# First attention on Trainium2: scores one unit further ahead on TensorE, bound and exponentials first in the turns of VectorE and ScalarE

### Which function is being tuned?

```python
def gqa_sweep(q, k, v):
    ...
        s = jnp.einsum('bqhgd,bkhd->bhgqk', qi, k).astype(jnp.float32) * scale
        p = jax.nn.softmax(s, axis=-1).astype(v.dtype)
        return jnp.einsum('bhgqk,bkhd->bqhgd', p, v)

def window_sink_attention(q, k, v, kc, vc, sink):
    ...
    p = jax.nn.softmax(jnp.concatenate([s_loc, s_ctx, sink_col], axis=-1), axis=-1).astype(v.dtype)
    o = (jnp.einsum('bnhgqk,bnkhd->bnqhgd', p[..., :3 * BLK], vw)
         + jnp.einsum('bnhgqc,bchd->bnqhgd', p[..., 3 * BLK:-1], vc))
# and the same two for the context tokens as queries, with the context as keys
```

### What was edited?

TensorE issues the scores of unit 0 ahead of the loop, and in turn a those of unit a+1 in place of unit a. ScalarE does the exponentials of unit a first in turn a, ahead of copying out unit a-2 and scaling unit a-1, and waits for the transposes of unit a-2 ahead of them. VectorE computes the bound of unit a first in turn a, ahead of copying out unit a-2 and scaling unit a-1. `mod_raw` and `mod_tile` keep their places at the ends of their turns. Amount and kind of work are the same.

```diff
@@ TensorE, attend_ab
+                scores(0)
                 for a in range(n + 2):
-                    if a < n:
-                        scores(a)
+                    if a + 1 < n:
+                        scores(a + 1)
                     if 1 <= a <= n:
                         probs_T(a - 1)
@@ ScalarE, attend_ab
                 for a in range(n + 2):
+                    if a < n:
+                        u = units[a]
+                        act.wait_ge(sem("nb_ready"), w.next("nb_ready"))
+                        if a >= 2:
+                            act.wait_ge(sem("pT_done"), a - 1)
+                        for c in range(2):
+                            ins = act.activation(PR[:, a % 2, c, 0:u.nk], PS[:, 2 * (a % 2) + c, 0:u.nk], ACT.Exp,
+                                                 bias=nb[:, a % 2, c:c + 1], scale=u.scale, accum_out=sm[:, a % 2, c:c + 1])
+                        if u.sinks is not None:
+                            ins = act.activation(es[:, a % 2, :], sn[:, a % 2, :], ACT.Exp)
+                        ins.then_inc(sem("exp_done"), 1)
                     if a >= 2:
                         b = a - 2
                         act.wait_ge(sem("pT_done"), w.next("pT_done"))
...
                         act.activation(PR[:, b % 2, 1, 0:units[b].nk], PR[:, b % 2, 1, 0:units[b].nk], ACT.Copy,
                                        scale=ri[:, b % 2, 1:2]).then_inc(sem("pn_act"), 1)
-                    if a < n:
...
-                        (the same exponentials, without the wait for pT_done)
                     if a in MOD_IN[0]:
                         mod_raw(MOD_IN[0][a])
@@ VectorE, attend_ab
                 for a in range(n + 3):
+                    if a < n:
+                        bound(units[a], a % 2)
                     if 2 <= a <= n + 1:
                         b = a - 2
...
                         dve.tensor_scalar(PR[:, p, 0, 0:u.nk], PR[:, p, 0, 0:u.nk], ri[:, p, 0:1], None, ALU.mult).then_inc(sem("pn_dve"), 1)
-                    if a < n:
-                        bound(units[a], a % 2)
```

### Where does the old version spend its time?

One profiled execution on the slowest core, in us unless ns is written; L12 is line 12 of the kernel. 1 busy time (PEld: TensorE's weight loads), 2 busy tenths in 40 slices (PEclk: granted clock), 3 DMA queues, 4 the chain that ended last, 5 costly groups with the idle time before them and its releaser, 6 DMA issues.

```text
span 2221.3 us, 30340 instructions
## 1 busy us (share of the span) xinstructions
PE 1914.1 (86%) x11975; PEld 1131.1 (51%) x11975; DVE 717.3 (32%) x1814; ACT 390.0 (18%) x865; POOL 20.9 (1%) x39
## 2 busy tenths in 40 slices
PE   6977897999999997699867998888886977789995
PEld 3434445666666663344434655444453754466652
DVE  2766645111111101761655111101113376431121
ACT  2125521000000001311431000000002122201111
POOL 0000000000000001000000000000000000000000
PEclk7989997999999999899988999999998998899998
DMA  9524404899999999812635999999999536379994
GB/s 295 209 77 118 152 1 154 340 426 429 424 427 427 426 429 357 292 66 76 228 114 192 399 428 425 429 426 426 428 426 335 186 114 266 128 298 424 423 423 176
DMA packets 134559, 656.32 MB, mean 295 GB/s; under 512 B 17624, under 2 KB 23231, under 8 KB 88926
## 3 DMA queue, kind: packets, MB, share of 16 engines
q1 hardware_dynamic: 115088, 621.95, 69.6%
q10 hardware_dynamic: 17102, 25.13, 3.1%
q0 software_dynamic: 2304, 8.39, 1.1%
HBM read 629.22 MB, written 26.21 MB: 295 GB/s over the span
## 4 chain that ended last, share of the span: by engine, by line
PE 54%; DMA 29%; DVE 12%; ACT 3%; issue 2%; SPq 0%; POOL 0%; DVEq 0%; ACTq 0%; POOLq 0%
DMA ring<-in_w_dram 23%; PE PS L1082 9%; PE PS L848 8%; PE PS L1128 6%; PE PS L1058 6%; PE PS L1026 5%; PE PS L1090 4%; DMA ring<-in_w_up_e_dram 3%; PE PS L759 2%; PE PS L1136 2%; PE PS L1229 1%; PE PS L977 1%; DMA ybuf<-V 1%; DVE mx L1813 1%; PE PS L956 1%
## 5 line engine op out<-in xcount | busy, mean ns | idle before, releaser
L1082 PE MATMUL PS<-ring,WK 128*64 128x256 f32 x3968 | 448.7, 381 | 39.3 <-DMA ring<-in_w_dram 36.5
L1082 PEld LDWEIGHTS PS<-ring,WK 128*64 128x64 f32 x3968 | 276.7, 137 | 194.5 <-DMA ring<-in_w_dram 54.5
L2148 DVE TENSOR_TENSOR WK<-PS,WK 128x256 f32<-128x256 f32 x80 | 34.0, 424 | 803.3 <-PE PS L1082 656.9
L1058 PE MATMUL PS<-WK,QT 128*128 128x128 f32 x2048 | 248.3, 282 | 8.3 <-DVE WK L2111 8.3
L1058 PEld LDWEIGHTS PS<-WK,QT 128*128 128x128 f32 x2048 | 239.1, 196 | 26.0 <-issue 17.3
L1128 PE MATMUL PS<-ring,WK 128*64 128x512 f32 x1008 | 229.4, 597 | 22.5 <-DMA ring<-in_w_dram 22.5
L848 PE MATMUL PS<-ring,HT 128*128 128x512 f32 x512 | 223.7, 592 | 0.0
L1331 ACT ACTIVATE V<-PS 128x512 f32<-128x512 f32 (+3 forms) x120 | 76.6, 639 | 831.6 <-PE PS L1128 628.9
L848 PEld LDWEIGHTS PS<-ring,HT 128*128 128x128 f32 x512 | 95.4, 190 | 111.0 <-issue 111.0
L1128 PEld LDWEIGHTS PS<-ring,WK 128*64 128x64 f32 x1008 | 68.4, 137 | 142.2 <-issue 107.7
L2137 DVE COPY WK<-PS 128x1024 f32<-128x1024 f32 x48 | 58.8, 1224 | 199.4 <-PE PS L1058 199.4
(11 more groups left out here) (304 smaller groups left out, 1717.7 us busy)
## 6 DMA issues: line engine op xcount, KB each, us to landing
ring<-in_w_dram SPq DMA_DIRECT2D x187, 2048.0 KB, 24.0
ring<-in_w_mod_dram SPq DMA_DIRECT2D x24, 2048.0 KB, 8.9
ring<-in_w_gate_e_dram SPq DMA_DIRECT2D x30, 1024.0 KB, 14.0
ring<-in_w_up_e_dram SPq DMA_DIRECT2D x30, 1024.0 KB, 16.7
ring<-in_w_down_e_dram SPq DMA_DIRECT2D x15, 2048.0 KB, 19.1
ring<-in_w_ada_dram SPq DMA_DIRECT2D x12, 2048.0 KB, 10.7
ybuf<-V ACTq DMA_DIRECT2D x126, 128.0 KB, 7.5
ring<-in_w_in_c_dram SPq DMA_DIRECT2D x6, 2048.0 KB, 19.2
```

The source lines that it names most:

```text
L1058: ins = pe.matmul(PS[:, B_T + k // 4, (k % 4) * P:(k % 4) * P + P], lhsT=Q4[:, t, k * P:(k + 1) * P], rhs=PICK[:, t, :], start=(t == 0), s ...
L1082: ins = pe.matmul(PS[64 * h:64 * h + 64, B_H1 + g, 0:256], lhsT=XT[:, k, 64 * par:64 * par + 64], rhs=wv[:, k, 256 * h:256 * h + 256], sta ...
```

### How long did it take before?

| | |
|---|---|
| median of 3 runs | 2223.6 us (2223.03 to 2228.3) |
| the profiled execution: time, span, mean granted TensorE clock | 2223.15 us, 2221.3 us, 0.944 |
| TensorE, VectorE, ScalarE busy | 86%, 32%, 18% of the span |
| chain that ended last | TensorE 54%, DMA 29%, VectorE 12%, ScalarE 3%, issue 2% |
| first attention in the trace | about 143.3 us (first scores) to 277 us |
| TensorE busy in 200 to 240 us | 30.68 us of 40 |

### What happened to the run time?

Slower: a run takes 0.88% more time than it did.

| | before | after |
|---|---|---|
| median | 2225.22 us (5 runs) | 2246.7 us (5 runs) |
| profiled execution: time, span | 2223.15, 2221.3 us | 2241.91, 2240.2 us |
| first attention, first scores to last values | 143.30 to 276.0: 132.7 us | 144.7 to 294.2: 149.5 us |

The ratio after to before is 1.0088, with a 95% interval of 1.0075 to 1.0101: 19.6 us slower, by the ratio. The forecast was 2230 us, 2222 to 2238. Of the 18.9 us between the two spans, 16.8 lie in the first attention; it also began 1.4 us later in this execution, behind code that the change does not touch, and the remaining 0.7 us come later.

A forecast was written before the change was run, and what follows sets the result against it. The prediction took a loop between TensorE, VectorE and ScalarE to set the pace; plus 3.4 (512 keys), plus 3.9 (256 keys) and minus 0.8 (masked) made about 6.5 us slower: 2230 us, range 2222 to 2238.

The forecast's parts named there:

- What bounds the attention: Where the change acts, no engine is full: a loop between TensorE, VectorE and ScalarE sets the pace.
- the bound ahead takes a wait away: VectorE: a unit's bound no longer waits until VectorE has scaled the unit before it.
- the exponentials enter another loop: ScalarE: exponentials wait for transposes of unit a-2 and precede scaling of unit a-1; 4.1 us or more between 512-key transposes.
- The turn with a tile: Turn behind a modulation tile: exponentials come between copying the tile out and the next transposes; about 6.3 us, before 4.78.
- Masked units: Attention units with a mask, whose bound is longer: minus 0.4 us per four turns with one tile, twice, minus 0.8.
- Plain turns: Turns without a tile, 512 keys: 4.1 us or more between transposes, against 4.1 to 4.2 before; the gain is used up.
- 18.0 us for four turns: Four turns with one tile, 512 keys, no mask: from 18.0 to 19.7 us, twice, plus 3.4.
- The sum: Whole kernel: plus 3.4 (512 keys), plus 3.9 (256 keys), minus 0.8 (masked), about 6.5 us slower.
- Nothing absorbs the delay: Behind the attention: TensorE busy 58.62 of 60 us, loaded weights wait for it, so nothing there swallows the delay.

### Why the prediction had the direction right and the size wrong

The main cause of the slowdown is the place of ScalarE's exponentials: ahead of the scaling of the unit before, and behind the copy of the modulation tile. With ScalarE's order alone put back, the kernel took 2216.28 us, ratio 0.9953 to the kernel before, where the full change has 1.0088. A turn below goes from one unit's transposes to the next unit's. In the attention, which takes 16.8 us longer, the cost comes in two parts. The engines wait longer: the eight turns with a tile grew by 6.7 us in all, and over the whole attention TensorE idles 7.2 us more. And the same TensorE work takes 9.7 us more, at a mean granted clock of 0.87 instead of 0.93.

- **What bounds the attention: right.** The forecast said that a loop between three engines sets the pace, that the bound ahead takes a wait away, and that the exponentials enter another loop. With only bound and scores ahead, a plain turn fell from 4.22 to 3.07 us; with the exponentials ahead as well, the same turn took 4.22 us again.
- **The turn with a tile: right where there is no mask, in size too.** The forecast was about 6.3 us instead of 4.78, and it measured 6.12; the units with 256 keys went from 3.9 to 4.9. ScalarE's queue does its instructions in the order given, so it sat 3.09 us until the tile was done, the last 1.6 of them with the next unit's bound ready. The Trainium skill, "PSUM — Partial Sum Buffer", section "Engine vs sequencer instructions", calls the queues of ScalarE, VectorE and GpSimd strictly first in, first out; by that rule what stands behind the copy waits with it, and the trace agrees: with the copy put behind the exponentials the wait was 0.38 us and the turn 4.78.
- **Masked units: a miss that is small.** The forecast had 0.4 us less per four turns. The two masked turns with a tile went from 6.53 to 6.21 and from 5.73 to 6.24 us.
- **Plain turns: nearly right.** The forecast had them as long as before. Those that the clock did not touch hardly moved: 4.72 against 4.73, 4.22 against 4.22, and 3.11 against 3.39 us. It called the plain step before 4.1 to 4.2 us, where the trace has 4.72, 4.22 and 3.93. Its 18.0 us for four turns with a tile, 512 keys and no mask is 17.65 in the trace (its own steps give 17.4), and at full clock they grew by 1.3 us and not by 1.7.
- **The sum: this step failed.** "Sum: about 6.5 us slower" added turns with TensorE's matmuls at the durations of before. As a sum of waits it came close, with idle time up by 7.2 us. But a term was put at nothing without a reason: TensorE's own work getting slower when the engine idles more between its bursts, and that was 9.7 us. Behind the second tile its idle time grew from 1.72 to 2.65 us, and the next 36 records took 5.92 us instead of 4.31, at a mean granted clock of 0.71. The Trainium skill, "TensorE: Matmul & The Clock Gate", section "What's actually happening", says that the default state of the clock is the throttled one and that activity releases it; the runs here agree. With unread matmuls put into the idle time and every wait left as it was, the attention took 139.0 us instead of 149.6, at 0.96, and the kernel ratio fell from 1.0088 to 1.0045. A smaller term was missing too: the attention's start, 9.07 us to the first transposes instead of 7.35, with a second unit's exponentials ahead of them.
- **Nothing absorbs the delay: right.** The 60 us behind the attention have TensorE busy 58.62 us both before and after.

The clock's cost goes with the longer tile turns: with the tile's copy moved behind the exponentials, both parts went (ratio 1.0015, TensorE busy 104.88 us, as before), and unread matmuls on top of that brought nothing clear of the noise (1.0010). What was left to win, the step from 1.0015 to 0.9953 or about 14 us, is lost to the exponentials standing ahead of the scaling.

Open: which turn is hit by the lower clock. The idle time right before it does not decide it. In the change, 2.07 us of idle time stood ahead of a slow stretch, and the same 2.07 us in the same turn before ahead of a fast one. With ScalarE's order put back, one such stretch is the old one and one is new (values matmuls in 3.33 us instead of 1.95). How much would be won if they were gone is open, and so is which of the two other parts, scores or bound ahead, brings the 10.5 us of that kernel. The 1.4 us by which the attention began later in the profiled execution of the change were not followed up; in the other runs it began between 142.4 and 144.2 us.

### What carries over to other kernels?

When engines work through fixed lists, moving a piece of work ahead of older work can delay whoever waits for the older work: draw the loop through each engine's list before and after. A copy that waits for a side job on another engine belongs behind work that is ready to run; here the place of eight such copies was worth 16 us. And where a change makes TensorE idle longer between bursts, allow for its matmuls at the lower clock as well as for the idle time; here they took 9.7 us more, beside 7.2 us of idle time.

### What did the runs show of the hardware?

The granted clock fell without any long pause: no wait of TensorE ahead of its transposes was over 3.1 us in the change. Behind the second tile of the change TensorE was busy 2.56 of 5.21 us, with 2.65 us idle, and then ran a stretch at a mean of 0.71. With ScalarE's order put back, an idle time of 1.23 us stood directly before such a stretch, the first row below. In the kernel before, TensorE kept its full clock from the second tile to the attention's end, second row, with up to 2.36 us idle ahead of transposes, third row:

```profile
235.76:241.69 5.93, 5.93 (x37) 3.81 (x37) 1.68 (x4) 3.35 (x10) 0.00 (x0) 0.71 0.75 315
178.49:276.02 97.53, 77.95 (x573) 42.63 (x572) 63.16 (x166) 59.18 (x174) 0.00 (x0) 1.00 0.49 150
218.59 1.06 PE L943 MATMUL PS<-ident,WK 128*128 128x128 f32 x8 [2.36 <-ACT WK L1445]
```

So no single idle time marks the fall in these traces. Filling idle time with matmuls that nobody reads made the kernel 9.6 us faster, although TensorE then had 20.5 us more to do.
